# Reordering two roundings and two rests around the last exponential of the last differential head

### What does this kernel compute?

```python
def diff_attend(q, k, v, lam):
    s = jnp.einsum('bqhzd,bkhzd->bhzqk', q, k).astype(jnp.float32)
    p = jax.nn.softmax(s, axis=-1)
    a = p[:, :, 0] - lam * p[:, :, 1]
    return jnp.einsum('bhqk,bkhe->bqhe', a.astype(v.dtype), v)
...
    def finish(o, z):
        L = o.shape[1]
        of = o.astype(jnp.float32)
        of = of * lax.rsqrt(jnp.mean(of * of, axis=-1, keepdims=True) + SUBLN_EPS)
        of = of * subln_gain.astype(jnp.float32) * (1.0 - lambda_init)
        return (of.reshape(B, L, D).astype(z.dtype) * jax.nn.silu(z)) @ w_out
```

### What does the change do?

In the last head alone, ScalarE rounds the first two turned blocks (`hi(h, 0)`, `hi(h, 1)`) in front of the exponential of the last slot, where they stood behind it. VectorE takes their rests (`lo(h, 0)`, `lo(h, 1)`) in front of the last `ratios` and `combine`, where they stood behind them. The order on TensorE and on the other engines, and all the waits, are the same. Heads 0 to 6 keep their order.

```diff
@@ ScalarE
                         if slot == 15:
+                            if not more:
+                                hi(h, 0)
+                                hi(h, 1)
                             prob(h, slot // 2, slot % 2)
...
                 def values(h, more):
-                    hi(h, 0)
-                    hi(h, 1)
+                    if more:
+                        hi(h, 0)
+                        hi(h, 1)
                     for n in range(STEPS):
@@ VectorE
                 def values(h, more):
+                    if not more:
+                        lo(h, 0)
+                        lo(h, 1)
                     ratios(h, 7)
                     combine(h, 7)
-                    lo(h, 0)
-                    lo(h, 1)
+                    if more:
+                        lo(h, 0)
+                        lo(h, 1)
```

### What did one profiled run look like?

How to read it: one execution, slowest core, us unless ns; L and a number is a source line. 1 busy time by engine, 2 the same in 40 slices (tenths; PEclk the granted TensorE clock), 3 DMA queues, 4 the chain that set the end, 5 groups by cost and what they waited for, 6 DMA issues and landing times. The chain is left out here.

```text
span 2309.9 us, 28736 instructions
## 1 busy us (share of the span) xinstructions
PE 2159.1 (93%) x10344; PEld 1762.6 (76%) x10344; DVE 1230.8 (53%) x1650; ACT 1015.8 (44%) x1563; POOL 617.6 (27%) x387
## 2 busy tenths in 40 slices
PE   6999999979999999999999989999999999998678
PEld 5887777757878888888887877877878777786456
DVE  5645545445322222232445577786777777687553
ACT  4435544444312222211234354566666666666531
POOL 2212222254022222222444541222212222221140
PEclk9999999989999999999999989999999999999889
DMA  3100001013222212222434331101011110110052
GB/s 115 49 28 28 28 9 32 13 38 127 100 92 80 73 64 82 73 100 79 148 100 128 136 128 37 37 28 50 27 37 41 36 50 23 41 41 19 12 207 101
DMA packets 46689, 152.40 MB, mean 66 GB/s; under 512 B 6160, under 2 KB 6576, under 8 KB 46496
## 3 DMA queue, kind: packets, MB, share of 16 engines
q1 hardware_dynamic: 42768, 137.68, 17.3%
q0 software_dynamic: 3856, 13.86, 1.8%
HBM read 132.38 MB, written 18.88 MB: 65 GB/s over the span
## 5 line engine op out<-in xcount | busy, mean ns | idle before, releaser
L214 PE MATMUL psum<-h_hi,w_hi 128*128 128x512 f32 x704 | 274.1, 389 | 1.7 <-POOL w_lo L199 1.7
L216 PE MATMUL psum<-h_hi,w_lo 128*128 128x512 f32 x704 | 273.9, 389 | 0.0
L215 PE MATMUL psum<-h_lo,w_hi 128*128 128x512 f32 x704 | 273.9, 389 | 0.0
L2407 ACT ACTIVATE diff_probs<-psum,diff_neg_max 128x1280 f32<-128x1280 f32 x128 | 170.2, 1330 | 123.9 <-DVE diff_neg_max L2598 122.5
L2598 DVE TENSOR_REDUCE diff_neg_max<-psum 128x1 f32<-128x1280 f32 x128 | 189.4, 1487 | 51.8 <-PE psum L2056 51.4
L1839 DVE SCALAR_TENSOR_TENSOR gu_ada_product<-gu_ada_w,gu_cond 128x1024 f32<-128x1024 f32 x48 | 94.9, 1977 | 212.8 <-DMA gu_ada_w<-in_ada_w 209.9
L199 POOL TENSOR_TENSOR w_lo<-w_whole,w_hi 128x1024 fp32r<-128x1024 f32 x44 | 105.3, 2394 | 367.5 <-ACT w_hi L190 367.5
L2115 PE MATMUL psum<-h_hi,w_hi 128*128 128x512 f32 x480 | 193.2, 402 | 7.4 <-DVE h_lo L1466 4.3
L2116 PE MATMUL psum<-h_lo,w_hi 128*128 128x512 f32 x480 | 190.1, 396 | 0.0
L2117 PE MATMUL psum<-h_hi,w_lo 128*128 128x512 f32 x480 | 189.8, 395 | 0.0
L2307 POOL TENSOR_SCALAR diff_probs<-diff_probs,diff_recip 128x1280 f32<-128x1280 f32 x64 | 85.6, 1337 | 285.9 <-DVE diff_probs L2615 285.9
(11 more groups left out here) (385 smaller groups left out, 4897.4 us busy)
## 6 DMA issues: line engine op xcount, KB each, us to landing
w_whole<-in_w_gu SPq DMA_DIRECT2D x44, 512.0 KB, 3.5
down_w_raw<-in_w_down SPq DMA_DIRECT2D x44, 512.0 KB, 3.4
w_whole<-in_da_w_in SPq DMA_DIRECT2D x30, 512.0 KB, 3.6
gu_ada_w<-in_ada_w SPq DMA_DIRECT2D x24, 512.0 KB, 4.2
w_whole<-in_w_in SPq DMA_DIRECT2D x23, 512.0 KB, 3.5
diff_rope_half<-in_rope SPq DMA_DIRECT2D x17, 512.0 KB, 4.1
mix<-in_x SPq DMA_DIRECT2D x8, 512.0 KB, 8.8
wo_w_raw<-in_w_o SPq DMA_DIRECT2D x8, 512.0 KB, 3.4
```

Source lines behind the costliest of these rows:

```text
L214: pe.matmul(out, wh, rh, start=(k == 0), stop=False)
L215: pe.matmul(out, wh, rl, start=False, stop=False)
L216: last = pe.matmul(out, wl, rh, start=False, stop=(k == KT - 1))
L2407: act.activation(dst, core.psum[:, 1536 * z:1536 * z + NKEY], ACT.Exp, bias=nm[:, qb % 2, z:z + 1], accum_out=rs[:, qb % 2, z:z + 1]).then ...
```

### What were the times without the change?

| | before |
|---|---|
| time, median of three runs | 2316.42 us |
| profiled execution, its own time | 2311.7 us |
| its span in the trace | 2309.9 us |
| TensorE (PE) busy | 2159.1 us, 93% |
| VectorE (DVE) busy | 1230.8 us, 53% |
| ScalarE (ACT) busy | 1015.8 us, 44% |
| mean granted TensorE clock | 0.981 |

### Did it help?

The kernel needs nearly the same time, 0.23% less.

The changed kernel takes 2310.33 us (median of 7 runs, 2307.91 to 2312.44), the kernel before 2315.98 us (7 runs, 2314.65 to 2319.38). The ratio is 0.9977, with a 95% interval of 0.9967 to 0.9987: faster by about 5.3 us (3.0 to 7.6).

A forecast was written before the change was run, and what follows sets the result against it. The last head's chain across three engines, ending in the first product, was taken as the bound; 2.1 us without the clock's help, likelier 3.6 to 4.5 us with it, gave 2312.5 us, range 2310.4 to 2315.6.

The forecast's parts named there:

- The moved work fits into gaps: Last head: both roundings (1.07 us) fit before the last exponential and both rests (1.28 us) before the ratios, with little or no delay.
- The first product starts 2.1 us earlier: Last head: the first product starts when the third block is turned, near 2150.5 us instead of 2152.61.
- the clock falls all the same: Last head: the less likely case, TensorE's clock still drops despite shorter idle time; gain 2.1 us.
- The clock stays high: Last head: the likelier case, shorter idle time may keep TensorE's clock high; gain 3.6 to 4.5 us.
- the stretch it named: Eight microseconds in the last head where the granted clock averaged 0.81, about 3 us at the lower level.
- The gain by then, 3.6 to 4.5 us: Last head, clock high: third block's product starts near 2153.3 us instead of 2156.87, and a later step gains a little.
- Either gain should pass through to the end, as nothing behind it waits for anything older: From the last head's products to the kernel's end: the 2.1 us or 3.6 to 4.5 us gain arrives whole.
- a way to end slower: Clock falling later in the head instead, or chains delayed in full (1.07 + 1.28 us): about 2318.8 us; slower, chance 0.04.

### Why was the prediction right, and where it was off?

The forecast was 2312.5 us, 3.9 us below the time of before, for two reasons: TensorE would no longer sit idle ahead of the first product of the last head, and the shorter idle time would keep its clock high. Measured was a ratio of 0.9977 (0.9967 to 0.9987), 5.3 us, and on a second timing 0.9984 (0.9975 to 0.9993), 3.7 us. The trace of the last head gives 3.64 us from the first turned block to the second copy of the head's output (36.47 to 32.83 us), and 3.62 us in a second profile; that copy ends the head. The first median, 2310.33 us, lies just under the forecast's lower end of 2310.4, but its kernel before also measured 0.4 us less than the one that the forecast started from. Of the two timings, the first (0.23%) falls where the forecast had put a chance of 0.30, faster by over 0.2%, and the second (0.16%) where it had put 0.66.

The main cause is that TensorE no longer sat idle just ahead of the first product (2.14 us before, none after), and that with this its time at the lower clock shrank; the idle time of 2.65 us ahead of the third turned block stayed. Four kernels split the 3.64 us, one profile each. They differ in the order and in whether matmuls whose result nobody reads filled TensorE's idle time, so that the clock stayed at 1.00. In the order of before the filler stood in the two idle times ahead of the first product, in the changed order in the one idle time of 2.46 us ahead of the sixteenth, each where that order's clock had fallen:

| end of the head, counted from the first turned block | clock falls | clock held up by filler |
|---|---|---|
| order of before | 36.47 us | 33.60 us |
| changed order | 32.83 us | 32.10 us |

At an equal, high clock the order is worth 33.60 - 32.10 = 1.50 us. The clock cost the order of before 2.87 us and the changed order 0.73 us, a difference of 2.14 us. Together that is 3.64 us. At the sixth product, ahead of any later fall, the order gives 1.45 us (12.10 to 10.65 us at the high clock) and the clock 2.89 us (14.99 to 12.10).

Point by point:

- The moved work fits into gaps: right. The two roundings ended 0.51 us before the last exponential could start, the two rests 0.35 us before the ratios. With the roundings alone moved the first product stayed at 6.50 us (before 6.47), because the rests were still behind the combination. With the rests alone moved they waited 1.97 us for the roundings and pushed the combination back by 1.6 us; 1.52 us of the head's gain was left, and the ratio was 0.9998. The whole gain needs both parts.
- The first product starts 2.1 us earlier: right as a position (6.47 to 4.12 us). As a gain, the forecast took the whole 2.1 us as what is left if the clock falls all the same, a case that no run shows. At an equal, high clock only 1.50 us passes on, because the third block still has to wait for the last combination; its product starts 1.48 us earlier, however early the first one is (8.72 us in the order of before with filler, 7.24 us in the changed order, both at the high clock). At the lower clock that wait may not have bound: as an estimate, two steps of 2.13 us, as the kernel before took them there (6.47 to 10.73 us), put the third at 4.12 + 2 x 2.13 = 8.38 us, after its rest was ready (7.18 us).
- The clock stays high: right for the stretch it named. The granted clock of 2147 to 2155 us went from 0.81 to 1.00. It needs the work in TensorE's idle time, not the early roundings and rests as such: with these early but the first product held until the combination, the clock fell, and the kernel took 2314.18 us (ratio 1.0001, 0.9990 to 1.0011). A shorter idle time alone did not do it either: with the rests alone moved, only 0.65 us of it was left, and the clock still fell.
- The gain by then, 3.6 to 4.5 us: right, on positions read from this one profile. The third product came 3.49 us earlier (10.73 to 7.24 us) and the sixth 4.34 us (14.99 to 10.65 us).
- "Either gain should pass through to the end, as nothing behind it waits for anything older": this step failed. No old wait came up, and behind the head nothing changed (21.37 us before and 21.41 us after from the copy to the first matmul of the output projection). But the clock fell after a later idle time of 2.46 us, which in the profile of before it had not, and 0.73 us went back: 4.33 us of gain at the sixteenth product, 3.64 at the end of the head. The forecast had a later fall only as a way to end slower.

That the head's 3.64 us comes so near the forecast's 3.9 is in part luck. The gain by the sixth product was larger than 3.9 us, and a later fall that was not in the forecast's sum took 0.7 us back. The clock's share also hangs on how long the low stretch happened to be: 6.8 us in the profile of before, about 3.4 us with the roundings alone moved. There the sixth product came at 13.59 us, which would make the clock's part by then 1.49 us instead of 2.89.

The clock has two levels in these rows, granted 0.50 and 1.00, that is 1.2 and 2.4 GHz. In the kernel before, TensorE was idle for 2.65 us, worked for 0.66 us and was idle again for 2.14 us; the clock fell in this second idle time, near 2151.9 us, and returned near 2158.7 while TensorE worked without a pause. The Trainium skill, page "TensorE: Matmul & The Clock Gate", section "Part 1: The HAM clock gate", says of these two levels that "the default state is throttled, and activity releases the throttle"; the trace agrees, as activity alone (filler in the two idle times) kept 1.00 through 2147 to 2160 us, where the kernel before had 0.74.

What stays open is the last 1 to 2 us of the first timing, 5.3 us against the head's 3.64; its interval (3.0 to 7.6 us) holds both. Single runs of the kernel before spread from 2310.04 to 2318.94 us within one comparison, more than the whole gain, and the low stretch of the order of before was 6.8 us long in one profile and 3.4 us with the roundings alone moved, which leaves TensorE's work as it was. The profile of the changed kernel also shows a granted clock of 0.87 from 2100 to 2120 us, ahead of the change, where that of before shows 1.00. How often any of these occurs in the timed runs was not measured.

### What carries over to other kernels?

Where the last pass of a pipeline has nothing to fill TensorE, look at the order of the engines that feed it: work that is ready early but stands behind a long chain in program order (here two rests behind exponential, ratios and combination) can go ahead of that chain; here the whole gain came only when both of its feeders moved together. Price such an idle time twice, once by its length at equal clock, up to the next wait, and once by the time that the following work runs at the lower clock; the second was the larger here, 2.14 against 1.50 us, from one profile of each kernel. For a difference of a tenth of a per cent count distances inside the trace from one fixed event to another, as the runs spread by more.

### What did the runs show of the hardware that was not expected?

Idle times of about the same length ended differently. The idle time of 2.44 to 2.46 us ahead of the sixteenth product was followed by a fall of the clock in both profiles of the changed kernel, within 0.2 us of its end, and in those with one part moved or the first product held, 0.8 to 1.6 us after it, but not in the profiles of before and of before with filler. With the rests alone moved, the clock also fell earlier in the head, 0.7 us after work had resumed from an idle time of only 0.65 us, which 0.66 us of work parted from one of 2.65 us. The low stretches among these lasted about 3.4 us each, and the one in the profile of before 6.8 us. No run shows what makes the difference.
